# Reordering loads, weight splits and modulation updates around the first attention of a fused two-block network

**Trace summary.** How to read it: one execution, slowest core, us unless ns; L and a number is a source line. 1 busy time by engine, 2 the same in 40 slices (tenths; PEclk the granted TensorE clock), 3 DMA queues, 4 the chain that set the end, 5 groups by cost and what they waited for, 6 DMA issues and landing times.

```text
span 1847.2 us, 20552 instructions
## 1 busy us (share of the span) xinstructions
PE 1679.6 (91%) x8247; PEld 1350.5 (73%) x8247; DVE 1135.9 (61%) x1346; ACT 834.3 (45%) x1129; POOL 144.3 (8%) x293
## 2 busy tenths in 40 slices
PE   8778899984989899989999959999999999789998
PEld 3656688863668688868888747888788888568887
DVE  1876767893989756585455756544655455655444
ACT  2443455543234445544444675343544344554343
POOL 4320010012631010000000000000000000000000
PEclk9878899997999899989999979999999999889999
DMA  9658368853019466536654524555456555225552
GB/s 299 236 161 255 133 235 309 296 208 114 2 38 334 153 219 247 175 111 206 221 198 161 194 71 171 192 183 192 150 182 205 183 193 194 91 92 204 183 184 90
DMA packets 165496, 335.45 MB, mean 182 GB/s; under 512 B 38773, under 2 KB 54461, under 8 KB 164250
## 3 DMA queue, kind: packets, MB, share of 16 engines
q1 hardware_dynamic: 144602, 292.63, 46.8%
q0 software_dynamic: 9696, 37.29, 5.5%
q10 hardware_dynamic: 11104, 4.23, 0.9%
HBM read 328.86 MB, written 6.83 MB: 182 GB/s over the span
## 4 chain that ended last, share of the span: by engine, by line
PE 69%; DVE 19%; ACT 4%; issue 3%; DMA 2%; POOL 2%; SPq 1%; DVEq 0%; ACTq 0%; POOLq 0%
PE ps L635 21%; PE ps L637 21%; PE ps L636 21%; DVE wlo L1715 5%; PE ps L720 2%; PE ps L1157 1%; ACT whi L1186 1%; SPq L532 1%; DVE work L1757 1%; DVE xlo L1720 1%; DVE work L2148 1%; DMA work<-in_mod_mix_w 1%; DVE X L1849 1%; DMA operands<-in_mod_ffn_w 1%; DVE small L1780 1%
## 5 line engine op out<-in xcount | busy, mean ns | idle before, releaser
L1715 DVE TENSOR_TENSOR wlo<-raw,whi 128x2048 fp32r<-128x2048 f32 (+2 forms) x247 | 559.4, 2284 | 303.0 <-ACT whi L1186 302.4
L1186 ACT ACTIVATE whi<-raw 128x2048 fp32r<-128x2048 f32 (+2 forms) x247 | 465.7, 1906 | 233.2 <-PE ps L637 185.8
L635 PE MATMUL ps<-whi,xhi 128*128 128x512 f32 (+2 forms) x1244 | 486.2, 391 | 26.3 <-DVE wlo L1715 15.3
L636 PE MATMUL ps<-wlo,xhi 128*128 128x512 f32 (+2 forms) x1244 | 478.7, 385 | 0.0
L637 PE MATMUL ps<-whi,xlo 128*128 128x512 f32 (+2 forms) x1244 | 478.6, 385 | 0.0
L635 PE MATMUL ps<-whi,hhi 128*128 128x512 f32 x736 | 295.5, 402 | 23.8 <-DVE hlo L1720 23.3
L635 PEld LDWEIGHTS ps<-whi,xhi 128*128 128x128 f32 x1244 | 240.5, 193 | 73.6 <-DVE wlo L1715 17.7
L636 PE MATMUL ps<-wlo,hhi 128*128 128x512 f32 x736 | 289.4, 393 | 0.0
L637 PE MATMUL ps<-whi,hlo 128*128 128x512 f32 x736 | 289.4, 393 | 0.0
L637 PEld LDWEIGHTS ps<-whi,xlo 128*128 128x128 f32 x1244 | 239.8, 193 | 45.7
L636 PEld LDWEIGHTS ps<-wlo,xhi 128*128 128x128 f32 x1244 | 240.8, 194 | 43.4
(11 more groups left out here) (347 smaller groups left out, 1610.8 us busy)
## 6 DMA issues: line engine op xcount, KB each, us to landing
raw<-in_mlp_w SPq DMA_DIRECT2D x64, 1024.0 KB, 5.3
raw<-in_ffn_w_gate SPq DMA_DIRECT2D x44, 1024.0 KB, 5.1
raw<-in_ffn_w_up SPq DMA_DIRECT2D x44, 1024.0 KB, 5.1
raw<-in_ffn_w_down SPq DMA_DIRECT2D x44, 1024.0 KB, 4.9
mod<-in_mod_ffn_w POOLq DMA_DIRECT2D x16, 1024.0 KB, 7.1
mod<-in_mod_mix_w POOLq DMA_DIRECT2D x12, 1024.0 KB, 6.6
work<-in_mod_mix_w SPq DMA_DIRECT2D x8, 1024.0 KB, 9.0
operands<-in_mod_ffn_w SPq DMA_DIRECT2D x8, 1024.0 KB, 8.1
```

The lines of the kernel that those rows point to most:

```text
L635: pe.matmul(o, lh, rh, start=start, stop=False)
L636: pe.matmul(o, lh, rl, start=False, stop=False)
L1186: act.activation(whi[:, c % SPL, 0:n], raw[:, c % RAW, 0:n], ACT.Copy).then_inc(hi_done, 1)
L1715: dve.tensor_tensor(wlo[:, c % RAW, 0:n], raw[:, c % RAW, 0:n], whi[:, c % SPL, 0:n].bitcast(F32), ALU.subtract).then_inc(lo_done, 1)
```

**Old kernel.**

| | us |
|---|---|
| median of 3 runs | 1848.71 (1847.08 to 1848.97) |
| profiled execution, own time | 1848.97 |
| its span | 1847.2 |
| PE busy | 1679.6 (91% of the span) |
| DVE busy | 1135.9 (61%) |
| ACT busy | 834.3 (45%) |
| POOL busy | 144.3 (8%) |

**Reference program.**

```python
def mla_mixer(h, cos, sin, w_in, q_norm, w_qb, kv_norm, w_kvb, w_o):
    z = h @ w_in
    cq = rms_norm(z[..., :Q_LORA], q_norm)
    ckv = rms_norm(z[..., Q_LORA:Q_LORA + KV_LORA], kv_norm)
    k_pe = apply_rope(z[..., Q_LORA + KV_LORA:], cos, sin)
    q = (cq @ w_qb).reshape(B, L, MLA_HEADS, QK_NOPE + QK_ROPE)
    q_pe = apply_rope(q[..., QK_NOPE:], cos[:, :, None, :], sin[:, :, None, :])
    ...
    return o @ w_o      # o: causal softmax attention, 8 heads

def modulation(cs, w, b):
    m = cs @ w + b
    shift, scale, gate = jnp.split(m, 3, axis=-1)
    return shift[:, None, :], scale[:, None, :], gate[:, None, :]
```

**Change tried.** On SyncE the fetches 2 and 3 go ahead of chunk 6 and the fetches 4 and 5 ahead of the chunks 7 and 8. On VectorE the pieces 0 and 1 go behind both rotations of the queries. On ScalarE the splits of the chunks 6 and 7 leave the attention loop and stand ahead of it, and ScalarE instead of GpSimd stores the lagged output matrices. In s5 the spreading of third 6 goes behind the token turns, and its copy-out behind the last feature copy. The relative bias no longer goes through a DRAM tensor before it is broadcast.

```diff
--- before.py
+++ after.py
@@ -243,8 +243,6 @@
         rope = sb("rope", [P, 2, T, 32])
         ps = ctx.enter_context(nc.psum_tensor("ps", [P, 8, 512], F32))
         s5_store = nc.dram_tensor("s5_store", (4, P, 2048), F32, kind="Internal").ap()
-        vrev_store = nc.dram_tensor("vrev_store", (HEADS, 384), F32, kind="Internal").ap()
-        vrev_kept = sem("vrev_kept")
         bias_store = nc.dram_tensor("bias_store", (HEADS, P * 386), F32, kind="Internal").ap()
 
         used = [0]
@@ -598,18 +596,22 @@
             sp.dma_start(G[:, 1, QL:QL + KVL], t["mla_kv_norm"].to_broadcast([P, KVL])).then_inc(small_in, 16)
             fetch(sp, 0)
             fetch(sp, 1)
-            for c in range(3, 7):
-                line(c)
+            line(3)
+            line(4)
+            line(5)
+            fetch(sp, 2)
+            fetch(sp, 3)
+            line(6)
             sp.wait_ge(glue_done, 1)
             load_row("lg1")
             load_row("lb1")
+            sp.wait_ge(pe_pass, passed(4))
+            fetch(sp, 4)
+            fetch(sp, 5)
             line(7)
-            fetch(sp, 2)
-            fetch(sp, 3)
             line(8)
-            sp.wait_ge(pe_pass, passed(4))
-            for n in range(4, 8):
-                fetch(sp, n)
+            fetch(sp, 6)
+            fetch(sp, 7)
             for dst, src in ((dskip, t["ssm_d"][0]), (bglu, t["ssm_b_glu"][0]), (b1c[:, 0:32], t["mlp_b1"][0]),
                              (b1c[:, 32:64], t["mlp_b1"][1]), (lru_bin, t["lru_b_in_2"][0]), (lru_cb, t["lru_conv_b_2"][0]),
                              (lru_br, t["lru_b_r_2"][0]), (lru_bi, t["lru_b_i_2"][0]), (lru_lam, t["lru_lambda_2"][0]),
@@ -1022,14 +1024,14 @@
 
             def s5():
                 c = FIRST["s5"]
+                for tt in range(T):
+                    token_turn("s5", 0, tt)
+                for tt in range(T):
+                    project("s5", c + 3, slice_bank(1, tt), tt, 1)
+                for tt in range(T):
+                    token_turn("s5", 1, tt)
                 acc_ready("s5", 1)
                 spread_third(6, (0, 1))
-                for tt in range(T):
-                    token_turn("s5", 0, tt)
-                for tt in range(T):
-                    project("s5", c + 3, slice_bank(1, tt), tt, 1)
-                for tt in range(T):
-                    token_turn("s5", 1, tt)
                 pe.wait_ge(modb_out, 14)
                 pe.wait_ge(feat_ok, FEAT0["s5"] + 4)
                 pe.wait_ge(s5_loaded, 64)
@@ -1439,6 +1441,8 @@
                     act.wait_ge(k_ps, b + 1)
                     act.activation(kT[:, 2 * b:2 * b + 2, :].rearrange("p h l -> p (h l)"), ps[:, b, :], ACT.Copy).then_inc(k_ok, 1)
                 hi(4)
+                act.wait_ge(s5_lag, 1)
+                act.dma_start(s5_store[0], c_lag.rearrange("p m r n -> p (m r n)")).then_inc(s5_kept[0], 16)
                 for g in range(2):
                     for b in range(2):
                         act.wait_ge(q_ps, 2 * g + b + 1)
@@ -1447,6 +1451,8 @@
                     act.wait_ge(qt_ps, g + 1)
                     act.activation(qpT[:, 2 * g:2 * g + 2, :].rearrange("p r l -> p (r l)"), ps[:, 4 * g + 3, :], ACT.Copy).then_inc(qt_ok, 1)
                 hi(5)
+                hi(6)
+                hi(7)
                 attention(0)
                 hi(8)
                 despread(1)
@@ -1476,8 +1482,6 @@
                     if n == 0:
                         if i == 1:
                             same_step()
-                        if i in (3, 6):
-                            hi(6 if i == 3 else 7)
                         if i in (2, 4, 5, 7):
                             q = {2: 4, 4: 6, 5: 8, 7: 10}[i]
                             s5_matrix(q, 6)
@@ -1490,7 +1494,6 @@
                 token_copy("s5", 0, 0, c + 1)
                 hi(c + 3)
                 token_copy("s5", 0, 1, c + 1)
-                despread(6)
                 hi(c + 4)
                 hi(c + 5)
                 for tt in range(T):
@@ -1500,6 +1503,7 @@
                 hi(c + 6)
                 for tt in range(T):
                     feature_copy("s5", 1, tt, uT)
+                despread(6)
                 for i in range(DUOS):
                     s = i % 3
                     act.wait_ge(phase_r, i + 1)
@@ -2006,10 +2010,7 @@
                 for tt in range(T):
                     dve.wait_ge(v_ps, 1) if tt == 0 else dve.wait_ge(pe_pass, passed(2))
                     dve.tensor_copy(V[:, tt, :], ps[:, 4 + 2 * tt:6 + 2 * tt, :].rearrange("p b n -> p (b n)")).then_inc(v_ok, 1)
-                piece(0)
                 for g in range(2):
-                    if g:
-                        piece(1)
                     dve.wait_ge(pe_pass, passed(3 + g))
                     for tt in range(T):
                         last = rotate([qp_tok[:, g, tt, :]], ps[:, 4 * g + 2, tt * L:(tt + 1) * L], tt, 4)
@@ -2017,6 +2018,8 @@
                             do(last)
                     last.then_inc(qp_ok, 1)
                     dve.wait_ge(qp_ok, g + 1)
+                piece(0)
+                piece(1)
                 lo(5)
                 attention(0)
                 lo(8)
@@ -2397,8 +2400,7 @@
                             do(last)
 
             pool.wait_ge(s5_in, 16 * 18)
-            pool.wait_ge(s5_lag, 1)
-            pool.dma_start(s5_store[0], c_lag.rearrange("p m r n -> p (m r n)")).then_inc(s5_kept[0], 16)
+            pool.wait_ge(zn_ok, 2)
             input_matrices(b_dg, 11, 13)
             pool.wait_ge(s5p_pool, 4)
             pool.wait_ge(s5_kept[0], 16)
@@ -2442,10 +2444,8 @@
                 pool.wait_ge(vrev_ok, 1)
 
 
-                pool.dma_start(vrev_store, vrev).then_inc(vrev_kept, 16)
-                pool.wait_ge(vrev_kept, 16)
                 pool.dma_start(bias_store[:, 0:P * 385].rearrange("h (q m) -> h q m", m=385)[:, :, 0:384],
-                               vrev_store.rearrange("h (o m) -> h o m", o=1).to_broadcast([HEADS, P, 384])).then_inc(bias_stored, 16)
+                               vrev.rearrange("h (o m) -> h o m", o=1).to_broadcast([HEADS, P, 384])).then_inc(bias_stored, 16)
                 pool.wait_ge(bias_stored, 16)
 
             def load_bias():
```

More of the change, by code:

```diff
@@ L1024, in s5 @@
                 c = FIRST["s5"]
-                acc_ready("s5", 1)
-                spread_third(6, (0, 1))
                 for tt in range(T):
@@ L1032, in s5 @@
                     token_turn("s5", 1, tt)
+                acc_ready("s5", 1)
+                spread_third(6, (0, 1))
                 pe.wait_ge(modb_out, 14)
```

**Outcome.** The edit cost 1.9% of the run time.

The changed kernel takes 1885.4 us (1884.68 to 1885.63), against 1847.89 us before: 1.9% slower, ratio 1.019 (95% interval 1.0177 to 1.0202), or 37.5 us more.

The account below looks back on a forecast made before the run. TensorE was taken to set the pace over the whole span, with the change acting in two stretches where it waits. 1848.7 + 11 (first attention) - 4 (s5) gave about 1855.5 us, range 1844 to 1865.

Parts of the forecast that it names:

- the bias store lies off the path: Store of the relative bias, now without the DRAM tensor: claimed not to affect the time, no size added.
- the mechanism: First attention: exponentials wait for the splits of chunks 6 and 7, whose loads queue behind fetches waiting for pieces 0 and 1.
- +11 us forecast: First attention: first exponential moves from 105.56 us to near 117, and all of the loop follows: plus 11 us.
- it saves nothing: First attention: GpSimd's earlier finish claimed to save nothing, since the loop follows the late first exponential.
- the 7 us: Ahead of the first attention: last turned queries copied about 7 us earlier than 98.78, but not gained in time.
- the burst: SyncE's loads in the first attention: 6 MiB from fetch 3 on, some 15 us and 2 us of start.
- Minus 4 us: Start of s5: without ScalarE's 2.98 us wait and 1.4 us copy, the splits come about 4 us earlier.

**Why the prediction was wrong.**

The forecast was 1855.5 us with a range of 1844 to 1865; 1885.4 us were measured. The direction was right, and 37.5 us were lost where about 7 were forecast. With the bias tensor put back alone the kernel took 1862.87 us, inside the range; it is the bias store that took the time out of it.

**The main cause of the measured time is a pair of losses, the larger of about 21 us.** That one is the broadcast of the relative bias from SBUF: taking the DRAM tensor out of the otherwise unchanged kernel cost 21.6 us (1.17%, 1869.57 us), and putting it back into the changed kernel brought 1885.4 down to 1862.87 us. The other, 15 us by the timed runs, is in the first attention, where ScalarE's list had the splits of two weight chunks ahead of the exponentials and SyncE's list had put the loads of these chunks behind fetches that wait: with the splits back in the loop the changed kernel (bias tensor in) took 1847.66 us, with the old order of loads 1846.86 us, against 1862.87 us with both changes.

**The step that failed: "the bias store lies off the path".** The prediction put the changed store at nothing and gave no reason. Nobody reads its result early: it is loaded at 1105.9 us, more than 400 us after it was issued. But the transfer itself uses the DMA engines that bring the weights. It went from 16.9 to 35.1 us, its packets from 109 to 327 ns each, and weight chunks issued meanwhile landed after 26.1 us in the median instead of 7.1. One split of ScalarE waited 23.9 us for its chunk, and TensorE had a gap of 17.4 us, behind which it ran for 4 us at a granted clock of 0.50. The kernel before had a wait of 9.3 us at the same place and no gap on TensorE, so what lay ready covered the 17 us of the old store and not the 35 of the new one. The step left out those who share the way of the data.

The Trainium skill, "SBUF — State Buffer", section "Door 1: The DMA port swizzle", says that a DMA's bandwidth depends on how many of 16 SBUF ports its partitions reach, at about 27.2 GB/s for each port, and that partitions 0 to 7 lie on two of them. An estimate by that page for 1.57 MB is 28.9 us; the trace has 35.1 us, 45 GB/s, which is of that size, if 6 us longer. No run here varied the number of partitions, so why the store from SBUF is slower is not shown; that it is slower, and what that costs, is.

**The attention: the mechanism was right, its size was not (+11 us forecast, +20 in the profile).** The forecast had the pieces 0 and 1 (VectorE's updates with modulation weights) done at 98 us, chunk 7 landed 17 us later at 115, its split done at 117, and the first exponential then; it came at 127.06 us. Three terms missed:

- The pieces were done at 104.0 us, 6 us later. The change lets GpSimd start its next block matrices without waiting for the lagged output matrices that VectorE builds. Of this the prediction said only that it saves nothing, and gave it no cost. It made VectorE's six operations on these matrices end at 83.2 us instead of 78.2. They took up to 2.3 us instead of 1.22, with GpSimd busy 9.69 of the 10 us from 70 to 80 and not 1.19. ScalarE now also waited for their end before it could copy the queries (83.62 us, before 79.43). With GpSimd's part undone the six took 1.22 to 1.23 us each, the pieces were done at 98.1 us as forecast, and the first exponential came 5.7 us earlier (120.60 us against 126.34, both with the bias tensor put back; timed, 1853.94 us against 1862.87, on different chips). For the same reason the 7 us by which moving the pieces was to bring the last turned queries forward were not seen: they were copied at 99.05 us, before at 98.78. With GpSimd's part undone they were copied at 92.23 us.
- Chunk 7 landed 19.8 us after piece 1, not 17. Chunk 8 and fetch 2 had been left out of the burst: 8 MiB, not 6, went out between 101.4 and 124 us.
- ScalarE's table load for the exponential, 1.28 us, had been hidden in its wait for VectorE; behind a split that ends last, it counts in full.

The Trainium skill, "SBUF — State Buffer", section "SBUF: two separate sides", says that a VectorE operation with two SBUF inputs and a GpSimd operation that reads SBUF exclude each other for the whole instruction. The traces agree that the two hold each other up: 1.22 us alone and up to 2.31 us beside GpSimd for the same tensor_tensor.

The 20 us are those of one profile. A second profile of the same order in this phase, that of the kernel with the bias tensor back, has the first exponential at 126.34 us, 0.7 us earlier, and the first norm behind the phase 5.7 us earlier (189.85 us, so +14.5). The one is of the slowest of its kernel's executions and the other of the fastest; why they differ was not tested. The timed loss of that kernel, 0.77% or 14 us, has the gain of 3 us of s5 in it, so it is 17 us by the timed runs, which lies between; 15 of them went with either undoing.

**s5: right, to within 1 us.** Minus 4 us was forecast for moving the spreading and copy-out of a modulation third behind the token turns and feature copies. From the last split ahead of the change to the table load of the scan loop it is 37.2 us instead of 40.7, so -3.5 us, as the copy-out took 1.1 us of the 4.4 us back. The part alone, in the kernel before, gave -3.1 us (ratio 0.9983, interval 0.9970 to 0.9996).

By the starts of the same VectorE instructions in the two profiles the 37.3 us are +20.2 up to the end of the attention, -3.1 from there to the bias store, +19.6 in the second MLP behind it, and 0.6 later. That these stretches have the causes named rests on the runs above, not on this sum.

**What to carry to other kernels.**

A DMA whose result nobody awaits is still a load on the way that the weights take: cost it by its duration and by who else transfers meanwhile, and hold that against the slack there. Fewer steps can be slower, as here one transfer of 35 us replaced two of 1.7 and 16.9 us. And before an in-order engine's work is moved ahead of a loop, follow its input back through the issuing queue: each of the two moves, splits ahead and loads behind, cost nothing alone that could be told from noise (both ratios 0.9995), and together they cost some 15 us.

**What was not expected of the hardware.**

The broadcast of 12 KB to 1.5 MiB ran at 93 GB/s from DRAM and at 45 GB/s from 8 partitions of SBUF, with the same 704 packets, and the weight chunks of the other queue, issued meanwhile, landed after 26.1 us in the median from SBUF and after 7.1 us from DRAM. A tensor_tensor of 128 x 1024 f32 went from 1.22 to as much as 2.31 us while GpSimd worked on SBUF.
